# Second norm split between two engines, a last weight transfer in two, and filler matmuls in the last expert

**Profile.** One profiled execution on the slowest core, in us unless ns is written; L12 is line 12 of the kernel. 1 busy time (PEld: TensorE's weight loads), 2 busy tenths in 40 slices (PEclk: granted clock), 3 DMA queues, 4 the chain that ended last, 5 costly groups with the idle time before them and its releaser, 6 DMA issues.

```text
span 1137.2 us, 20156 instructions
## 1 busy us (share of the span) xinstructions
PE 967.9 (85%) x8085; PEld 504.7 (44%) x8086; DVE 409.1 (36%) x999; ACT 269.7 (24%) x421; POOL 20.9 (2%) x51
## 2 busy tenths in 40 slices
PE   8999999997689979666969969696996999968974
PEld 7899999742125524111414314141442444423431
DVE  6987777742113323111313313131331332312324
ACT  6634364411112212111202202121221221111211
POOL 4000000100000000000000000000000000000000
PEclk9999999999889989888989979797998999989987
DMA  9664267999998999999999999999999999999996
GB/s 355 271 243 149 75 258 303 393 395 435 430 430 349 427 439 424 436 430 433 433 426 437 428 436 431 430 436 425 437 430 433 433 426 437 428 435 432 429 422 263
DMA packets 22114, 442.48 MB, mean 389 GB/s; under 512 B 2752, under 2 KB 4288, under 8 KB 6592
## 3 DMA queue, kind: packets, MB, share of 16 engines
q1 hardware_dynamic: 21936, 441.72, 91.7%
q10 hardware_dynamic: 144, 0.26, 0.1%
HBM read 440.34 MB, written 1.05 MB: 388 GB/s over the span
## 4 chain that ended last, share of the span: by engine, by line
DMA 66%; PE 28%; DVE 2%; ACT 1%; issue 1%; SPq 1%; DVEq 0%
DMA ring<-in_w_gu 35%; DMA ring<-in_w_dn 30%; PE bank L968 6%; PE bank L1006 4%; PE bank L626 4%; PE bank L627 4%; PE bank L628 4%; DMA ring<-in_w_in 1%; PE bank L885 1%; PE bank L870 1%; PE bank L698 1%; DVE split L1237 1%; ACT split L1046 0%; PE bank L845 0%; PE bank L826 0%
## 5 line engine op out<-in xcount | busy, mean ns | idle before, releaser
L968 PE MATMUL bank<-ring,arena 128*32 128x512 f32 x3136 | 411.7, 663 | 121.4 <-DMA ring<-in_w_gu 121.4
L968 PEld LDWEIGHTS bank<-ring,arena 128*32 128x32 f32 x3136 | 138.9, 120 | 361.4 <-issue 185.7
L1006 PE MATMUL bank<-ring,arena 128*32 128x512 f32 x1568 | 183.8, 599 | 28.7 <-DMA ring<-in_w_dn 28.5
L1606 DVE TENSOR_SCALAR arena<-bank 128x256 f32<-128x256 f32 x49 | 20.8, 425 | 437.5 <-PE bank L968 437.5
L1204 ACT ACTIVATE arena<-arena 128x256 f32<-128x256 f32 x49 | 20.5, 418 | 455.5 <-DVE arena L1606 455.5
L1006 PEld LDWEIGHTS bank<-ring,arena 128*32 128x32 f32 x1568 | 66.3, 110 | 109.8 <-issue 80.6
L626 PE MATMUL bank<-split 128*128 128x256 f32 (+1 forms) x352 | 109.2, 310 | 5.0 <-DVE split L1250 1.7
L627 PE MATMUL bank<-split 128*128 128x256 f32 (+1 forms) x352 | 107.1, 304 | 0.0
L628 PE MATMUL bank<-split 128*128 128x256 f32 (+1 forms) x352 | 107.0, 304 | 0.0
L1210 ACT ACTIVATE arena_split<-bank,arena 128x512 fp32r<-128x512 f32 x49 | 33.7, 687 | 203.7 <-PE bank L1006 203.7
L1237 DVE TENSOR_TENSOR split<-ring,split 128x1024 fp32r<-128x1024 f32 x57 | 69.8, 1226 | 16.9 <-ACT split L1046 16.6
(11 more groups left out here) (284 smaller groups left out, 770.5 us busy)
## 6 DMA issues: line engine op xcount, KB each, us to landing
ring<-in_w_gu SPq DMA_DIRECT2D x61, 4096.0 KB, 28.9
ring<-in_w_dn SPq DMA_DIRECT2D x30, 4096.0 KB, 21.9
ring<-in_w_in SPq DMA_DIRECT2D x10, 2048.0 KB, 10.6
ring<-in_w_gu SPq DMA_DIRECT2D x4, 2048.0 KB, 10.3
ring<-in_w_branch SPq DMA_DIRECT2D x2, 2048.0 KB, 8.4
ring<-in_w_dn SPq DMA_DIRECT2D x2, 2048.0 KB, 9.2
ring<-in_w_gu SPq DMA_DIRECT2D x4, 1024.0 KB, 24.9
ring<-in_w_dn SPq DMA_DIRECT2D x4, 1024.0 KB, 25.2
```

What stands on the lines that cost most here:

```text
L968: last = pe.matmul(bank[0][SLOTS * q:SLOTS * (q + 1), :], xgT[:, c % 2, c // 2, :], piece(PIECES_E * step + k)[:, o:o + 512], start=(c == ...
L1006: last = pe.matmul(bank[2][r:r + SLOTS, :], actT[:, f % 2, SLOTS * (f // 2):SLOTS * (f // 2 + 1)], piece(PIECES_E * step + GU_PIECES)[:, f ...
```

**Starting point.**

| what | value |
|---|---|
| time, median of 3 runs (lowest to highest) | 1140.39 us (1138.46 to 1141.26) |
| profiled execution, its own time / its span | 1138.99 us / 1137.2 us |
| PE busy / DVE busy / ACT busy | 85% / 36% / 24% |
| DMA, whole program | 442.48 MB, mean 389 GB/s |
| chain that ended last: DMA / PE / DVE / ACT | 66% / 28% / 2% / 1% |
| ACT_TABLE_LOAD, L1204, mean of 49 | 1283 ns |
| scatter that runs in the last item's pass (L885, 8 matmuls, at 1114.26 us, granted clock 1.00) | 1.20 us |
| granted clock, 1124 to 1125 / 1125 to 1126 / 1126 to 1127 us | 1.00 / 0.61 / 0.50 |

**Task.**

```python
h = layer_norm(DN_ALPHA * h + mix, ln1_g, ln1_b)
# moe_ffn: top 4 of 32 experts for each token
gu = xb @ w_gu[e] + b_gu[e]                 # 1024 x 2048 weights, float32
x_glu, x_lin = jnp.split(gu, 2, axis=-1)
act = x_glu * jax.nn.sigmoid(SWIGLU_ALPHA * x_glu) * (x_lin + 1.0)   # after clamping
y = act @ w_dn[e] + b_dn[e]                 # 1024 x 1024 weights, float32
h = layer_norm(DN_ALPHA * h + ffn, ln2_g, ln2_b)

def layer_norm(x, g, b):
    mu = jnp.mean(x, -1, keepdims=True)
    var = jnp.mean(jnp.square(x - mu), -1, keepdims=True)
    return (x - mu) * lax.rsqrt(var + LN_EPS) * g + b
```

**Change tried.** Three things change. VectorE keeps the statistics of the first tile, and ScalarE takes those of the second: one pass over banks 6 and 7 sums the row (Identity with accumulation), a second pass sums the squared distance from the mean (Square with accumulation). The square root and the scaling of the first tile are placed between these passes and after them. The w_dn piece of the last expert comes in five parts, of 2, 2, 2, 1 and 1 rows of blocks (1024 KB for two), in place of four. In the last expert TensorE runs filler matmuls before each wait for a part (14 of them, 4 before the last), and 8 before the last scatter.

```diff
-TAIL_PARTS = 4
+GU_TAIL = (1, 1, 1, 1)
+DN_TAIL = (2, 2, 2, 1, 1)
...
+        part_mean, part_var = small[:, 192:194], small[:, 194:196]
+        mean_32, mean_neg = small[:, 196:197], small[:, 197:198]
...
+        at_glu = at[0]
         glu, sig, act = (take(2 * P) for _ in range(3))
+        passed = arena[:, at_glu:at_glu + 512]
...
-            for j, parts_in in ((1, gu_tail), (DN, dn_tail)):
+            for j, cut, w, parts_in in ((1, GU_TAIL, 2 * D_FF, gu_tail), (DN, DN_TAIL, D, dn_tail)):
                 wait_free(E - 1, j)
-                for q in range(TAIL_PARTS):
-                    w = PIECE_WORDS // TAIL_PARTS
-                    load_part(E - 1, j, q * w, (q + 1) * w, piece_in[j] if q == 0 else parts_in[q - 1])
+                for q in range(len(cut)):
+                    a = sum(cut[:q])
+                    load_part(E - 1, j, a * w, (a + cut[q]) * w, piece_in[j] if q == 0 else parts_in[q - 1])
...
-            def expert(e, step, begin=None, end=None, tail_parts=1):
+            dn_starts = [sum(DN_TAIL[:q]) for q in range(len(DN_TAIL))]
+
+            def expert(e, step, begin=None, end=None, in_parts=False):
...
-                        elif k == 1 and tail_parts > 1:
+                        elif k == 1 and in_parts:
+                            keep_busy(14, 3)
                             pe.wait_ge(gu_tail[part - 1], 16)
...
-                        part, at_part = f * tail_parts // KC, f % (KC // tail_parts) == 0
-                        if part > 0 and at_part:
-                            pe.wait_ge(dn_tail[part - 1], 16)
+                        if in_parts and f in dn_starts[1:]:
+                            keep_busy(14 if f < KC - 1 else 4, 0)
+                            pe.wait_ge(dn_tail[dn_starts.index(f) - 1], 16)
...
-                end = expert(e, RING + e, end, tail_parts=TAIL_PARTS if e == E - 1 else 1)
+                end = expert(e, RING + e, end, in_parts=e == E - 1)
+            keep_busy(8, 0)
             scatter_last(end + 1)
...
-            for tt in range(TT):
+            def second_std(tt):
                 sc.wait_ge(var2, tt + 1)
                 sc.activation(lrstd[:, tt:tt + 1], lrstd[:, tt:tt + 1], ACT.Sqrt).then_inc(std2, 1)
-                if tt == 0:
-                    for j in range(2):
-                        cols = slice(j * 512, (j + 1) * 512)
-                        sc.wait_ge(rstd2, 1)
-                        sc.wait_ge(centred, j + 1)
-                        sc.activation(h[:, tt, cols], h[:, tt, cols], ACT.Copy,
-                                      scale=lrstd[:, tt:tt + 1]).then_inc(scaled, 1)
+
+            def scale_first(j):
+                cols = slice(j * 512, (j + 1) * 512)
+                sc.wait_ge(rstd2, 1)
+                sc.wait_ge(centred, j + 1)
+                sc.activation(h[:, 0, cols], h[:, 0, cols], ACT.Copy, scale=lrstd[:, 0:1]).then_inc(scaled, 1)
+
+            sc.wait_ge(final_ps, 2)
+            for j in range(2):
+                link(sc.activation(passed, bank[6 + j][:, :], ACT.Identity, scale=-1.0 / (32 * D),
+                                   accum_out=part_mean[:, j:j + 1]))
+            sc.activation(mean_32, part_mean[:, 0:1], ACT.Identity, bias=part_mean[:, 1:2]).then_inc(mean_sb, 1)
+            second_std(0)
+            sc.wait_ge(mean_sb, 1)
+            for j in range(2):
+                last = sc.activation(passed, bank[6 + j][:, :], ACT.Square, scale=1.0 / 32, bias=mean_32,
+                                     accum_out=part_var[:, j:j + 1])
+                if j == 0:
+                    link(last)
+            last.then_inc(var_sb, 1)
+            scale_first(0)
+            second_std(1)
+            scale_first(1)
...
-            def second_statistics(tt):
-                v.wait_ge(final_ps, tt + 1)
-                for j in range(2):
-                    last = v.bn_stats(bn6[:, 12 * tt + 6 * j:12 * tt + 6 * j + 6], bank[4 + 2 * tt + j][:, :])
-                link(last)
-                link(v.bn_aggr(lstat[:, 2 * tt:2 * tt + 2], bn6[:, 12 * tt:12 * tt + 12]))
-                v.tensor_scalar(lrstd[:, tt:tt + 1], lstat[:, 2 * tt + 1:2 * tt + 2], LN_EPS, None, ALU.add).then_inc(var2, 1)
-
-            def second_norm(tt):
-                for j in range(2):
-                    cols = slice(j * 512, (j + 1) * 512)
-                    last = v.scalar_tensor_tensor(out=h[:, tt, cols], in0=bank[4 + 2 * tt + j][:, :],
-                                                  scalar=lstat[:, 2 * tt:2 * tt + 1], in1=norm_g[:, cols],
-                                                  op0=ALU.subtract, op1=ALU.mult)
-                    if tt == 0:
-                        last.then_inc(centred, 1)
-                if tt == 0:
-                    v.wait_ge(std2, 1)
-                    v.reciprocal(lrstd[:, 0:1], lrstd[:, 0:1]).then_inc(rstd2, 1)
-                    return
-                link(last)
-                v.wait_ge(std2, tt + 1)
-                link(v.reciprocal(lrstd[:, tt:tt + 1], lrstd[:, tt:tt + 1]))
-                for j in range(2):
-                    cols = slice(j * 512, (j + 1) * 512)
-                    v.scalar_tensor_tensor(out=h[:, tt, cols], in0=h[:, tt, cols], scalar=lrstd[:, tt:tt + 1],
-                                           in1=norm_b[:, cols], op0=ALU.mult, op1=ALU.add).then_inc(fin_sb, 1)
-
             v.wait_ge(ln2_in, 32)
-            for tt in range(TT):
-                second_statistics(tt)
-                second_norm(tt)
+            v.wait_ge(final_ps, 1)
+            for j in range(2):
+                last = v.bn_stats(bn6[:, 6 * j:6 * j + 6], bank[4 + j][:, :])
+            link(last)
+            link(v.bn_aggr(lstat[:, 0:2], bn6[:, 0:12]))
+            v.tensor_scalar(lrstd[:, 0:1], lstat[:, 1:2], LN_EPS, None, ALU.add).then_inc(var2, 1)
+
+            halves = [slice(j * 512, (j + 1) * 512) for j in range(2)]
+            for j in range(2):
+                v.scalar_tensor_tensor(out=h[:, 0, halves[j]], in0=bank[4 + j][:, :], scalar=lstat[:, 0:1], in1=norm_g[:, halves[j]],
+                                       op0=ALU.subtract, op1=ALU.mult).then_inc(centred, 1)
+            v.wait_ge(std2, 1)
+            v.reciprocal(lrstd[:, 0:1], lrstd[:, 0:1]).then_inc(rstd2, 1)
+            v.wait_ge(mean_sb, 1)
+            link(v.tensor_scalar(mean_neg, mean_32, 32.0, None, ALU.mult))
+            v.wait_ge(final_ps, 2)
+            v.wait_ge(var_sb, 1)
+            v.tensor_scalar(lrstd[:, 1:2], part_var[:, 0:1], part_var[:, 1:2], LN_EPS, ALU.add, ALU.add).then_inc(var2, 1)
+            for j in range(2):
+                last = v.scalar_tensor_tensor(out=h[:, 1, halves[j]], in0=bank[6 + j][:, :], scalar=mean_neg, in1=norm_g[:, halves[j]],
+                                              op0=ALU.add, op1=ALU.mult)
+            link(last)
+            v.wait_ge(std2, 2)
+            link(v.reciprocal(lrstd[:, 1:2], lrstd[:, 1:2]))
+            for j in range(2):
+                v.scalar_tensor_tensor(out=h[:, 1, halves[j]], in0=h[:, 1, halves[j]], scalar=lrstd[:, 1:2], in1=norm_b[:, halves[j]],
+                                       op0=ALU.mult, op1=ALU.add).then_inc(fin_sb, 1)
```

More of the change, by code:

```diff
@@ L353, in build @@
         gu_early = [sem(f"gu_early{e}") for e in range(2)]; dn_early = sem("dn_early")
-        gu_tail, dn_tail = ([sem(f"{n}_tail{q}") for q in range(1, TAIL_PARTS)] for n in ("gu", "dn"))
+        gu_tail, dn_tail = ([sem(f"{n}_tail{q}") for q in range(1, len(cut))] for n, cut in (("gu", GU_TAIL), ("dn", DN_TAIL)))
         out_done = sem("out_done")
@@ L383, in build @@
         ownerT_sb = sem("ownerT_sb"); slot_gate_sb = sem("slot_gate_sb"); ydn_lo_sb = sem("ydn_lo_sb")
-        var2 = sem("var2"); std2 = sem("std2"); fin_sb = sem("fin_sb")
+        mean_sb = sem("mean_sb"); var_sb = sem("var_sb"); var2 = sem("var2"); std2 = sem("std2"); fin_sb = sem("fin_sb")
         rstd2 = sem("rstd2"); centred = sem("centred"); scaled = sem("scaled"); fin0_sb = sem("fin0_sb")
```

**Forecast.** The weight stream bounds the kernel up to the last expert; only the last 30 us change. Filler +1.2, scatter -0.9, norm -0.7 give -0.4 us, or +0.9 with the load exposed, middle +0.2: 1140.5 us, 8 in 10 between 1138.0 and 1142.7.

**Outcome.** The edit hardly moved the run time (+0.45%).

The changed kernel took 1144.74 us (median of 6 runs, 1143.05 to 1148.24), the kernel before 1138.95 us over its 6 runs (1138.46 to 1141.26). The ratio is 1.0045, 95% interval 1.0033 to 1.0057: slower by about 5.1 us by the ratio (the two medians differ by 5.8 us). The profiled executions took 1143.83 us (span 1142.0) and 1138.99 us (span 1137.2).

A forecast was written before the change was run, and what follows sets the result against it.

The forecast's parts named there:

- sum with the table load exposed: End of the kernel: all terms with the 1.28 us load before the square root, +0.9 us; load exposure one chance in two.
- filler delays the last down product: Last expert, TensorE: 88 fillers at 57 ns, 5.0 us, against 3.8 us of waits; last down product ends 1.2 us later.
- last w_dn part in two: Last expert's last transfer: cutting it in two brings nothing, since TensorE and no longer the transfer is late.
- scatter: Last scatter: filler holds the clock, so 1.20 us at full clock instead of 2.07, about 0.9 us off the path.
- norm up to its last VectorE pair, load exposed: Second norm: ScalarE's passes take about 3.7 us for 4.4, 0.7 us saved; an exposed table load costs 1.28 us.
- The strongest other side: Slower side: low clock during filler, 88 matmuls costing 10 us not 5, and load exposed: about 1146 us.

**Why the prediction was wrong.**

The forecast was 1140.5 us, 1138.0 to 1142.7, most likely no change; measured was 1144.74 us, 0.45% above the kernel before. It was built on 1140.39 us for the kernel before, a median of 3 runs; over 6 runs that kernel took 1138.95 us. This base alone put the forecast 1.4 us nearer to the outcome, which is luck.

**The main cause.** The change makes two stretches at the very end longer, and nothing hides them. TensorE finishes the last down product 3.3 us later (24.25 us after the start of the last expert, 20.93 before), and the second norm with its stores takes 2.2 us longer (12.44 us, 10.28 before). A scatter shorter by 0.4 us gives little back: 5.0 us in the profiles, 5.1 by the ratio of the timed runs. With only the new norm the kernel took 1141.6 us (ratio 1.0019, 1.0009 to 1.0029), with only the filler 1140.04 us (1.0016, 1.0004 to 1.0028): each is a loss alone.

The prediction's sum with the table load exposed was +0.9 us. The steps that failed, with what the profiles put in their place, fill, but for rounding, the 4.2 us from there to +5.0:

| step of the prediction | predicted, us | measured, us |
|---|---|---|
| filler delays the last down product | +1.2 | +1.4 |
| last w_dn part in two | 0 | +1.3 |
| clock in the first piece of the last expert | not in it | +0.7 |
| scatter | -0.9 | -0.4 |
| norm up to its last VectorE pair, load exposed | +0.6 | +0.5 |
| last VectorE pair beside GpSimd's addition | 0 | +1.0 |
| stores behind the pair | 0 | +0.7 |

**Filler: right in kind, too cheap.** The prediction priced the 88 filler matmuls at 57 ns each, set 3.8 us of transfer waits against them and got 1.2 us. A block of 14 adds about 1.0 us and not 0.8: block and product together repeat every 1.89 us. The block has 0.89 us of that, and the product between two blocks 1.00 us, where it takes 0.86 us in an unbroken run (estimate: 32 records in a run took 3.64 us and 8 alone 1.07). Why the product costs more there was not tested; the filler uses TensorE in another shape (128*128) than the product (128*32), and a filler in the product's shape was not tried. With the filler alone the delay was 1.39 us. That is near to 1.2, but in part by luck: six blocks at 1.03 us less 3.8 us of waits would be 2.4 us, and in that profile the clock rose 0.6 us earlier than in the kernel before.

**The split: wrong in company.** "Cutting the last transfer in two brings nothing" was true alone (1138.7 us, ratio 1.0000) and false with the filler. Two rows of blocks of the down product write different quarters of bank 2 and run side by side on TensorE, so one row takes 1.05 us and two take 1.07. Parted by a filler, they run one after the other. Taking only the split out of the whole change gave a ratio of 1.0024 in place of 1.0045, and the stretch from the first filler to the eviction fell from 17.16 to 15.90 us: 1.26 us, 1.0 for the second row and 0.3 for the four fillers. The prediction did not ask which matmuls share the array. The page "TensorEngine Tiling (Array Packing)" of the Trainium skill, section "Overview", says that an array divided for small operands works as several independent tiles; these rows agree with it.

**What is left of TensorE's delay** is 0.7 us that no part of the change explains: in the profile after, the granted clock rose from 0.50 to 1.00 some 5.4 us after the start of the last expert, in two kernels with the same filler 4.1 and 4.0 us after it, and 40 matmul records took 7.16 us where those took 6.50 and 6.46. It happens before the first filler of that expert. Whether it is chance between executions stays open; the spread of the timed runs (1143.05 to 1148.24) leaves room for it. In the kernel before the clock rose 4.7 us after the start, so against that clock the filler would stand some 0.3 us higher and this term as much lower (an estimate: half of the time between the rises).

**Scatter: half the gain, and not clearly the filler's.** Predicted -0.9 us, measured -0.44 between the eviction and the first statistics. The 1.20 us that the prediction took as the goal was a scatter whose operands all lay ready. The last scatter has to wait between its halves for VectorE's low part, so at full clock it takes 1.44 us where it took 2.07, and the first statistics wait for six of its eight matmuls only. What the rest of the scatter gained shows further on in the new norm, whose first pass on ScalarE waits for all eight: from the eviction to the end it is 15.28 us with the norm alone, whose scatter ran at half clock, and 14.60 us with the whole change less the split, whose scatter ran at full clock: 0.7 us. And three profiles without filler (split alone, and both with the early table) also held a granted clock of 1.00 and a scatter of 1.43 us. Credit for the clock was given from one trace.

**Norm: the saving was there, three costs ate it.** Predicted was -0.7 us, with an even chance of an exposed table load; what comes behind the second variance was taken as unchanged. The load was exposed. With it put ahead of the first pass by an early square root, the norm and the stores fell to 11.10 us, from 12.44 in the kernel after (same clock in the scatter): 1.34 us, the load. Then the second variance starts 3.66 us after the first statistics and not 4.59 as with the old norm at the same clock: 0.93 us earlier, so the saving on that stretch is real. The page "ScalarE: Activation LUTs" of the Trainium skill, section "What ACT_TABLE_LOAD costs", gives 1283 ns for the load, as here, and a drain of about 1380 ns beside it; from the end of the small activation before it (1131.47) to the square root (1132.78) this trace has 1.31 us in all, so the drain is not seen and the measurement decides.

The second cost was not in the prediction at all. The new order lets GpSimd's second addition to the first tile (h and the bias, both in SBUF) start together with the last VectorE pair (h and the bias in SBUF too), and the pair took 2.42 us for 1.42. With the addition cut to 16 columns the pair took 1.41 us. The page "SBUF — State Buffer" of the Trainium skill, section "SBUF: two separate sides", calls the port pair of these two engines an exclusive lock and names a VectorE operation with two SBUF inputs against a GpSimd one that reads SBUF. The trace agrees: one operation of each was stretched (VectorE 0.75 to 1.75 us, GpSimd 1.27 to 1.79), while the VectorE operations just before, which read a bank in PSUM and one tensor in SBUF, kept their 0.74 us under GpSimd's first addition. In the kernel before, where GpSimd's addition ended 0.2 us after the pair's start, the first operation of the pair took 0.76 us: an overlap as short as that cost next to nothing.

The third cost lies in the stores. SyncE starts them in order, the first tile's second half must wait for GpSimd's addition, and the second tile's stores wait behind it: in the kernel after the last store started 0.3 us after the pair's end, and the end came 2.9 us behind it and not 2.5. With the early table and the short addition the norm and the stores took 9.52 us, 1.58 us less than with the full addition, against 10.35 us for the old norm at the same clock. But that run leaves out work that a whole kernel has to do, so these 0.83 us are not a saving that is shown. An estimate with the early table and the full addition at its unstretched 1.27 us: it started at 1132.90 us there, so it would end at 1134.17 us, three stores 0.38 us apart would follow, and the last would start at 1134.96 us, 7.56 us after the first statistics. With the old norm at the same clock it started after 7.75 us. So of the saving of 0.93 us some 0.2 us would reach the end, even without the load in the path and without the stretch.

**The strongest other side** was forecast at about 1146 us, by a filler at half clock and an exposed load. The load was exposed; the filler ran at granted clock 1.00. The time came near to it by another way.

**What to carry to other kernels.**

Before you fill a wait, ask whether there is one left at each place: on a path that is already behind its transfers, filler is delay, and a split that parts matmuls which run side by side doubles their time (1.05 us each, where both took 1.07). When work moves from one engine to another, follow what the new order starts at the same moment as what (a table load, an addition on GpSimd beside a VectorE operation with two inputs in SBUF), and add those prices to the sum. Follow the chain to the very last store: where stores start in a fixed order, the one that is ready last holds back those behind it, and a saving on another engine can end there. In the last microseconds of this kernel nothing hid the losses: they added up to the 5.0 us of the profiles.

**What was not expected of the hardware.**

- Four 128x512 float32 matmul records of one row of blocks take 1.05 us on TensorE and eight of two rows take 1.07 us.
- An Identity pass with accumulation over 512 columns took 0.60 us plus 0.19 us for reading the accumulator, 0.72 us from one pass to the next: 0.03 us more than the plain eviction's 0.69.
- VectorE and GpSimd, each with its operands in SBUF, stretched each other by 1.00 and 0.52 us; the stores of the same tile at that time did not.
- The granted clock in the last scatter differed between profiles with the same TensorE work before it: 0.50 with the norm alone, 1.00 with the same kernel and an early square root on ScalarE. One profile of each does not tell the cause.
